# Squares summed on VectorE, a longer warm-up, and a half-used value tile in two passes

### What is the reference?

```python
D_MODEL, SEQ, CHUNK, HEAD_DIM, N_HEADS_B = 1024, 1024, 64, 64, 8
ATT_LEFT_CHUNKS = 8          # each 64-token chunk sees itself and 8 before it

def _rmsnorm(x, g):
    return x * lax.rsqrt(jnp.mean(x * x, axis=-1, keepdims=True) + EPS) * g

def _mixer_b(q, k, v, rel_bias):
    ...
    s = jnp.einsum('bnqhd,bnkhd->bhnqk', q, kb) * (HEAD_DIM ** -0.5)
    s = jnp.where(valid, s + bias, NEG_INF)
    p = jax.nn.softmax(s, axis=-1)
    return jnp.einsum('bhnqk,bnkhd->bnqhd', p, vb)

# layer 0
h = _rmsnorm(x, g_mix[0])
u_a, v_a, q_b, k_b, v_b = jnp.split(h @ w_in[0], split_pts, axis=-1)
y_a = _mixer_a(u_a, v_a, ...)              # gated MLP over blocks of 128 tokens
y_b = _mixer_b(q_b, k_b, v_b, b_rel[0])
x = x + jnp.concatenate([y_a, y_b], axis=-1) @ w_out[0]
x = x + _swiglu(_rmsnorm(x, g_ffn[0]), f_wg[0], f_wu[0], f_wd[0])
# layer 1: convolution module, SwiGLU; then the final RMS norm
```

### Which lines change?

- Sum of squares: the seven adds of a tile's squares all go to VectorE, one tile behind `x_lo`. GpSimd has none.
- `xg` is no longer multiplied out tile by tile on VectorE in the first loop, but added once from `x_hi` and `x_lo` after the keys were taken.
- Warm-up: 30 products in place of 9.
- The first value tile: VectorE copies the 64 columns of `x_hi` and of `x_lo` side by side into `x_first` (128 columns). Two products, with the high and with the low weights, replace three; rows 0 to 63 of the result are the high part, rows 64 to 127 the low part. The halo's probabilities of that chunk are turned twice, into both halves, and the product with the values sums over all 128 rows. The statistics' column for that tile is made twice, once for each half.
- Gains: only the first 8 columns of `chan` are loaded ahead of the first loop, the rest behind the fourth weight load.

```diff
@@ -63,10 +63,9 @@
 PE_TAPS = (10, 10, 12, 11, 11, 10, 14, 18)
 VE_TAPS = tuple(CONV_W - a for a in PE_TAPS)
 DIAGONALS = 64
-WARM_UP = 9
+WARM_UP = 30
 X2_STEP = 5
 HALO_BLOCK = 4
-POOL_SQUARES = NT - 2
 GROUP = 512
 GROUPS = -(-D_FF // GROUP)
 UNIT_BUFS = 6
@@ -116,6 +115,7 @@
         x_raw = put("x_raw", [P, NT, BAND], at_x_lo + 2 * BAND * 4)
         at_kt = place["now"]
         x_lo = put("x_lo", [P, NT, BAND], at_x_lo, F32R)
+        x_first = put("x_first", [P, NT, P], at_x_lo + NT * BAND * 4, F32R)
         kt = put("kt", [P, MT, BAND], at_kt)
 
         q_halo = put("q_halo", [P, HEADS, HALO])
...
@@ -375,6 +376,7 @@
             load(1)
             for i in range(2, 4):
                 load(i)
+            sp.dma_start(chan[:, NT:N_COLS], per_channel[:, NT:N_COLS]).then_inc(gains_loaded, 16)
             sp.dma_start(ws[:, :, :], w_ws).then_inc(tables_loaded, 16)
             sp.dma_start(lng[:, :], bass.AP(tensor=ln_g.tensor, offset=0, ap=[[0, P], [1, MIX]])).then_inc(tables_loaded, 16)
             sp.dma_start(lnb[:, :], bass.AP(tensor=ln_b.tensor, offset=0, ap=[[0, P], [1, MIX]])).then_inc(tables_loaded, 16)
@@ -414,12 +416,6 @@
             pool.memset(q_halo[:, :, :], 0.0).then_inc(q_cleared, 1)
             pool.memset(q_own[:, :, :], 0.0).then_inc(q_cleared, 1)
 
-            for k in range(1, POOL_SQUARES):
-                pool.wait_ge(squared, k + 1)
-                if k > 1:
-                    pool.wait_ge(band_added, k - 1)
-                pool.tensor_tensor(band_sumsq[:, :], band_sumsq[:, :], band_square[:, k % 3, :], ALU.add).then_inc(band_added, 1)
-
         @block.tensor
         def _(pe):
             def weights(i):
@@ -471,11 +467,15 @@
                 keys(0, k)
                 keys(1, k)
 
-            pe.wait_ge(band_summed, 1)
+            pe.wait_ge(band_added, NT - 1)
             for half in range(2):
                 pe.matmul(ps[:, 6 + half, 0:HALF], ones[:, :], band_sumsq[:, half * HALF:(half + 1) * HALF], start=True, stop=True)
             for t in range(VT):
                 t0 = max(P * t - CHUNK, 0)
+                if t == 0:
+                    for at in (0, CHUNK):
+                        pe.matmul(ps[at:at + CHUNK, 6, HALF:HALF + 1], band_sumsq[:, 0:CHUNK], ones[:, 0:1], start=True, stop=True)
+                    continue
                 last = pe.matmul(ps[:, 6, HALF + t:HALF + t + 1], band_sumsq[:, t0:t0 + P], ones[:, 0:1], start=True, stop=True)
             last.then_inc(stats_done, 1)
             for m in range(2, MT):
@@ -495,6 +495,13 @@
                         t0 = max(P * t - CHUNK, 0)
                         if k == 0:
                             free(n)
+                        if t == 0:
+                            if k == 0:
+                                pe.wait_ge(first_copied, 2)
+                            for i, w in enumerate((wa_hi, wa_lo)):
+                                last = pe.matmul(ps[:, bank(n), :], x_first[:, k, :], w[:, j % UNIT_BUFS_A, cols],
+                                                 start=(k == 0 and i == 0), stop=(k == NT - 1 and i == 1))
+                            continue
                         for i, (x, w) in enumerate(((x_hi, wa_hi), (x_hi, wa_lo), (x_lo, wa_hi))):
                             last = pe.matmul(ps[:, bank(n), :], x[:, k, t0:t0 + P], w[:, j % UNIT_BUFS_A, cols],
                                              start=(k == 0 and i == 0), stop=(k == NT - 1 and i == 2))
@@ -509,6 +516,7 @@
                 w = weights(Q_LOAD + m // 2)
                 if m == 0:
                     pe.wait_ge(va_gelu, 2)
+                    pe.wait_ge(xg_ready, 1)
                 at = (m % 2) * QUERIES
                 for k in range(NT):
                     last = pe.matmul(ps[:, 4 + m // 2, at:at + QUERIES], w[:, (m % 2) * D + k * P:(m % 2) * D + (k + 1) * P],
@@ -548,7 +556,8 @@
                         last = pe.transpose(ps[:, 4 + n // 4, (n % 4) * P:(n % 4 + 1) * P], p[:, n * P:(n + 1) * P], ident[:, :])
                     elif n == 4:
 
-                        last = pe.transpose(ps[0:CHUNK, 5, 0:P], p[:, 0:CHUNK], ident[:, :])
+                        for at in (0, CHUNK):
+                            last = pe.matmul(ps[at:at + CHUNK, 5, 0:P], p[:, 0:CHUNK], ident[:, :], start=True, stop=True)
                     else:
                         last = pe.transpose(ps[:, 4, n * P:(n + 1) * P], p[:, CHUNK + n * P:CHUNK + (n + 1) * P], ident[:, :])
                 last.then_inc(turned, 1)
@@ -575,8 +584,8 @@
                             last = pe.matmul(into, v_tok[:, 1 + n, m * P:(m + 1) * P],
                                              probs_t[:, u % 4, n * P + pair * HD:n * P + (pair + 1) * HD], start=(n == 0), stop=False)
                         else:
-                            last = pe.matmul(into, v_tok[0:CHUNK, 0, m * P:(m + 1) * P],
-                                             probs_t[0:CHUNK, u % 4, n * P + pair * HD:n * P + (pair + 1) * HD], start=False, stop=True)
+                            last = pe.matmul(into, v_tok[:, 0, m * P:(m + 1) * P],
+                                             probs_t[:, u % 4, n * P + pair * HD:n * P + (pair + 1) * HD], start=False, stop=True)
                 last.then_inc(pv_done, 1)
 
             def fill(s):
@@ -874,7 +883,7 @@
             def gain(name, n):
                 return chan[:, COLS[name] + n:COLS[name] + n + 1]
 
-            se.dma_start(chan[:, :], per_channel).then_inc(chan_loaded, 16)
+            se.dma_start(chan[:, 0:NT], per_channel[:, 0:NT]).then_inc(chan_loaded, 16)
 
             def high_a(j, part=slice(0, D), done=wa_hi_ready):
 
@@ -941,8 +950,8 @@
                     se.activation(probs_t[:, u % 4, :], ps[:, 4:6, :].rearrange("p a n -> p (a n)")[:, 0:KEYS], ACT.Copy
                                   ).then_inc(turned_taken, 1)
                 else:
-                    se.activation(probs_t[:, u % 4, 0:BANK], ps[:, 4, :], ACT.Copy)
-                    se.activation(probs_t[0:CHUNK, u % 4, BANK:KEYS], ps[0:CHUNK, 5, 0:P], ACT.Copy).then_inc(turned_taken, 1)
+                    se.activation(probs_t[:, u % 4, :], ps[:, 4:6, :].rearrange("p a n -> p (a n)")[:, 0:KEYS], ACT.Copy
+                                  ).then_inc(turned_taken, 1)
 
             exps(0)
             exps(1)
@@ -973,6 +982,7 @@
                 se.activation(square[:, n % 2, 0:width], xq[:, n, QUERIES - width:QUERIES], ACT.Square).then_inc(squared, 1)
 
 
+            se.wait_ge(gains_loaded, 16)
             for n in range(NT):
                 se.wait_ge(chunk_taken, chunk_at["out"] + n + 1)
                 se.activation(h_hi[:, n, :], xq[:, n, own_cols], ACT.Copy, scale=gain("g_ffn", n)).then_inc(h_hi_ready, 1)
@@ -1142,25 +1152,27 @@
 
             low_a(0, slice(0, D // 2), (first_hi_ready, 1), first_lo_ready)
             ve.wait_ge(chan_loaded, 16)
+
+            def add_band(k):
+                ve.wait_ge(squared, k + 1)
+                if k > 1:
+                    ve.wait_ge(band_added, k - 1)
+                ve.tensor_tensor(band_sumsq[:, :], band_sumsq[:, :], band_square[:, k % 3, :], ALU.add).then_inc(band_added, 1)
+
             for k in range(NT):
                 ve.wait_ge(x_hi_ready, k + 1)
                 if k >= 2:
 
                     ve.wait_ge(squared, k - 1)
-                    ve.wait_ge(xg_ready, k - 1)
+                    ve.wait_ge(x_lo_ready, k - 1)
                 ve.scalar_tensor_tensor(out=x_lo[:, k, :], in0=x_raw[:, k, :], scalar=gain("g_mix", k), in1=x_hi[:, k, :].bitcast(F32),
                                         op0=ALU.mult, op1=ALU.subtract).then_inc(x_lo_ready, 1)
-                ve.tensor_scalar(xg[:, k, :], x_raw[:, k, Q0:BAND], gain("g_mix", k), None, ALU.mult).then_inc(xg_ready, 1)
                 if k == 1:
                     low_a(1, hi=(second_hi_ready, 1), done=second_lo_ready)
                     low_a(0, slice(D // 2, D))
-
-            ve.wait_ge(squared, NT)
-            last_squares = band_square[:, POOL_SQUARES % 3, :]
-            ve.tensor_tensor(last_squares, last_squares, band_square[:, (POOL_SQUARES + 1) % 3, :], ALU.add).then_inc(last_added, 1)
-            ve.wait_ge(last_added, 1)
-            ve.wait_ge(band_added, POOL_SQUARES - 1)
-            ve.tensor_tensor(band_sumsq[:, :], band_sumsq[:, :], last_squares, ALU.add).then_inc(band_summed, 1)
+                if k >= 2:
+                    add_band(k - 1)
+            add_band(NT - 1)
             for j in range(2, 4):
                 low_a(j)
             ve.wait_ge(root_ready, 2)
@@ -1175,11 +1187,15 @@
 
             take_keys(0)
             low_a(4)
+            ve.tensor_copy(x_first[:, :, 0:CHUNK], x_hi[:, :, 0:CHUNK].bitcast(F32)).then_inc(first_copied, 1)
+            ve.tensor_copy(x_first[:, :, CHUNK:P], x_lo[:, :, 0:CHUNK].bitcast(F32)).then_inc(first_copied, 1)
             take_keys(1)
             low_a(5)
             take_keys(2)
             low_a(6)
             take_keys(3)
+
```

(9 more changed lines are left out.)

### Where does the old version spend its time?

The page is one execution under the profiler, slowest core; times in us unless marked ns, Lnnn a source line. Parts: engine busy times, 40 slices in busy tenths (PEclk is TensorE's granted clock), DMA queues, the critical chain, the costliest instruction groups (busy, mean ns, idle before and its releaser), DMA issues.

```text
span 477.2 us, 7594 instructions; the slowest of 8 cores (474.2 to 477.2 us)
## 1 busy us (share of the span) xinstructions
PE 455.1 (95%) x2955; PEld 381.2 (80%) x2955; DVE 342.7 (72%) x651; ACT 265.3 (56%) x396; POOL 13.6 (3%) x15
## 2 busy tenths in 40 slices
PE   3999999999989999999999999999989799999994
PEld 3989888888869967676787676999987577889883
DVE  0988356044563877988789744999976969997992
ACT  2942250133356767575576534544828599877972
POOL 1620000000000000000000000000000000000000
PEclk9999999999999999999999999999998899999998
DMA  7988994052200968885589999755662699999921
GB/s 201 330 222 276 316 327 145 0 168 99 88 1 2 297 231 258 275 253 188 176 257 301 342 343 312 258 187 189 196 223 84 186 295 312 331 311 319 336 117 46
DMA packets 19924, 104.94 MB, mean 220 GB/s; under 512 B 2352, under 2 KB 5296, under 8 KB 8752
## 3 DMA queue, kind: packets, MB, share of 16 engines
q1 hardware_dynamic: 19744, 104.28, 67.8%
q10 hardware_dynamic: 144, 0.17, 0.3%
HBM read 103.92 MB, written 0.52 MB: 219 GB/s over the span
## 4 chain that ended last, share of the span: by engine, by line
PE 88%; DVE 4%; ACT 2%; DMA 2%; POOL 2%; issue 1%; SPq 0%; ACTq 0%; DVEq 0%; POOLq 0%
PE ps L648 14%; PE ps L652 13%; PE ps L649 13%; PE ps L499 9%; PE ps L774 7%; PE ps L676 6%; PE ps L801 4%; PE ps L463 4%; PE ps L613 4%; DMA x_raw<-in_x_band 2%; POOL band_sumsq L421 2%; PE ps L594 2%; PE ps L514 2%; PE ps L528 1%; PE ps L661 1%; DVE w_lo L1304 1%
## 5 line engine op out<-in xcount | busy, mean ns | idle before, releaser
L1304 DVE TENSOR_TENSOR w_lo<-wring,w_hi 128x1024 fp32r<-128x1024 f32 (+1 forms) x148 | 168.0, 1162 | 27.3 <-ACT w_hi L962 24.9
L962 ACT ACTIVATE w_hi<-wring 128x1024 fp32r<-128x1024 f32 (+1 forms) x148 | 146.4, 1011 | 61.6 <-PE ps L652 53.9
L652 PE MATMUL ps<-w_hi,h_lo 128*128 128x512 f32 (+1 forms) x192 | 72.2, 376 | 2.5 <-DVE h_lo L1494 2.5
L648 PE MATMUL ps<-w_hi,h_hi 128*128 128x512 f32 (+1 forms) x192 | 74.1, 386 | 0.0
L649 PE MATMUL ps<-w_lo,h_hi 128*128 128x512 f32 (+1 forms) x192 | 72.0, 375 | 0.0
L652 PEld LDWEIGHTS ps<-w_hi,h_lo 128*128 128x128 f32 x192 | 36.5, 190 | 9.5 <-DVE h_lo L1494 3.0
L648 PEld LDWEIGHTS ps<-w_hi,h_hi 128*128 128x128 f32 x192 | 36.5, 190 | 8.8 <-issue 2.5
L649 PEld LDWEIGHTS ps<-w_lo,h_hi 128*128 128x128 f32 x192 | 36.6, 191 | 6.0
L1438 DVE SCALAR_TENSOR_TENSOR acc<-z,chan,acc 128x128 f32<-128x128 f32 x136 | 36.9, 341 | 0.0
L648 PE MATMUL ps<-w_hi,a_hi 128*128 128x512 f32 x88 | 35.2, 400 | 0.0
L649 PE MATMUL ps<-w_lo,a_hi 128*128 128x512 f32 x88 | 34.6, 393 | 0.0
(11 more groups left out here) (223 smaller groups left out, 730.4 us busy)
## 6 DMA issues: line engine op xcount, KB each, us to landing
wring<-in_w_up SPq DMA_DIRECT2D x40, 1024.0 KB, 7.7
wring<-in_w_dn SPq DMA_DIRECT2D x22, 1024.0 KB, 10.6
wring<-in_w_mix SPq DMA_DIRECT2D x13, 1024.0 KB, 16.3
wring<-in_w_conv SPq DMA_DIRECT2D x8, 1024.0 KB, 10.8
wring<-in_w_up_last SPq DMA_DIRECT2D x8, 512.0 KB, 5.8
wring<-in_w_proj SPq DMA_DIRECT2D x4, 1024.0 KB, 6.2
x_raw<-in_x_band SPq DMA_DIRECT2D x8, 352.0 KB, 9.6
bias<-in_near SPq DMA_DIRECT2D x1, 1024.0 KB, 20.3
```

The costliest lines, as they stand in the source:

```text
L648: pe.matmul(into, x_hi, w_hi[:, buf, cols], start=start, stop=False)
L652: return pe.matmul(into, x_lo, w_hi[:, buf, cols], start=False, stop=stop)
L962: se.activation(w_hi[:, buf, 0:words], unit_in(j), ACT.Copy).then_inc(hi_ready, 1)
L1304: ve.tensor_tensor(w_lo[:, buf, 0:words], unit_in(j), w_hi[:, buf, 0:words].bitcast(F32), ALU.subtract).then_inc(lo_ready, 1)
```

### How long did it take before?

| | |
|---|---|
| time, median of 3 (lowest to highest) | 478.12 us (477.67 to 507.83) |
| the profiled execution: time | 479.01 us |
| its span on the slowest core (all: 474.2 to 477.2) | 477.2 us |
| TensorE busy | 455.1 us (95%) |
| VectorE busy | 342.7 us (72%) |
| ScalarE busy | 265.3 us (56%) |
| GpSimd busy | 13.6 us (3%) |
| HBM traffic | 104.4 MB, 219 GB/s over the span |

### What was predicted before the run?

TensorE was taken to bound the first 95 us and to stay the bound: 478.1 - 3.3 (key loop: warm-up 1.5, waits 1.8) - 1.8 (value tile) + 0.3 (given back) = 473.3 us, range 471.3 to 476.3.

### What happened to the run time?

The edit saved 1.1% of the run time.

The changed kernel took 472.65 us (median of 4, 472.32 to 472.91) beside 478.24 us for the kernel before: a ratio of 0.9887 with a 95% interval of 0.9867 to 0.9906, so 4.5 to 6.4 us less. A second set of runs on another chip gave 0.9881 (0.9864 to 0.9899). The forecast was 473.3 us. One of the four executions of the kernel before, of 507.83 us, was in a slower state and is left out of the ratio.

The account below looks back on a forecast made before the run.

Parts of the forecast that it names:

- the waits: First key loop, last 36 pairs: TensorE no longer waits for `x_lo`; 13.47 us less 36 times 0.325 gives 1.8 us.
- the late gains: Gains loaded later, behind the first loop's start: said to lie in VectorE's and the queue's slack, with no time counted.
- what the value tile gives back: Extra statistics column product, a few tens of nanoseconds, and two extra small products in attention: 0.3 us lost together.
- The add itself: First key loop: one add on VectorE takes 0.89 us and fits with `x_lo` into TensorE's 1.94 us per tile.
- the small `xg` multiply: First key loop on VectorE: takes 1.75 us while GpSimd adds the squares, and TensorE waits for `x_lo` three times.
- The warm-up: Before the keys: thirty products end about 11.4 us, keys start at higher clock; first twelve pairs 5.1 us, 1.5 saved.
- The value tile: Value products: one of three dropped in eight channel tiles, 8 times 0.227 us, 1.8 us saved.
- That the sum passes to the end: Whole kernel: TensorE stays the bound after the first 95 us, so the summed gain reaches the end, 473.3 us.
- The rival: Clock stays low through warm-up until 15.7 us, keys delayed 4.2 us and begin slow: about 479.3 us; no separate chance.

### Why was the prediction right, and where it was off?

The time, 472.65 us, is 0.65 us under the 473.3 forecast and inside its range. The mechanism is in the main the one forecast, but it was forecast as a sum of independent parts, which it is not, and three terms were mis-sized: the waits, the late gains and what the value tile gives back. The main cause of the gain is that TensorE no longer waits for `x_lo` in the last six tiles of the first loop. While GpSimd added the squares, it and VectorE took turns: a tile took the 0.94 us of `x_lo` and then 1.57 us of the add, so VectorE made one `x_lo` per 2.5 us, while TensorE needs 1.94 us for a tile. With the adds on VectorE (0.88 us each) the loop ended at 26.8 us (mean of the cores) in place of 30.9. With only the squares put back on GpSimd it ended at 29.2 us and the kernel lost 2.2 to 2.5 us.

**The waits (forecast 1.8 us).** The 36 pairs of the last six tiles took 14.28 us before and 11.61 after on the mean of the cores, 2.7 us less. The forecast was read from one core, the slowest, where they took 13.47 us. On that core the clock rose latest and the first twelve pairs ended latest (18.16 us, mean 16.64), so part of the delay by GpSimd lay hidden behind its late start. The add itself was judged rightly: 0.88 us, off TensorE's path. What was read too narrowly was who is held up: the prediction named the small `xg` multiply, 1.75 us in place of 0.29. With that multiply gone and the squares on GpSimd, `x_lo` itself took 2.22 us (median) in place of 0.94. The move also set back a second limit that lay close behind: before, the last sum of squares ended at 30.54 us on the mean of the cores, 0.38 us ahead of the statistics' products that need it, and after, at 25.19 us, 1.6 us ahead.

**The warm-up (forecast 1.5 us for the first twelve pairs).** The thirteenth pair started 1.5 us earlier on the mean of the cores, as forecast, but that the size came out is in part luck: 0.6 us of it belongs to the gains below, which the forecast put at nothing. The warm-up's own worth depends on the rest: put into the kernel before by itself it gave nothing (ratio 1.0003, 0.9994 to 1.0012), since TensorE then waited for VectorE instead; taken back to 9 products in the changed kernel it cost 1.3 to 1.4 us of the loop. Its end was placed at 11.4 us, and it came at 10.6 (mean of the cores). The first `x_hi` is ready at about 9.0 us, so the warm-up overruns it. How much of that is hidden behind the wait for the second weight was not isolated; other counts of products were not tried.

**The late gains (forecast: in the slack, 0).** This step failed. Loading 4 KB in place of 168 KB ahead of the loop brought the first tile forward; putting the whole table back started the first `x_hi` 0.62 us later and moved the loop's end by 0.65 us (means of the cores, one execution of each). The prediction looked at whether the gains would come too late for their readers and not at what they kept from coming early.

**The value tile (forecast 1.8 us, less 0.3).** The part for the products was exact: from the third key group to the queries the cores took 59.17 us before and 57.36 after, 1.81 us less, eight products of 0.227 us. Of the 0.3 us to be given back, the statistics took 0.2 us, where the prediction had a few tens of nanoseconds, but attention became 0.2 us shorter (48.32 us from the queries to the output projection before, 48.11 after). The products of the halo's probabilities with the values no longer have 64-row products among those of 128 rows, which gives 0.41 and 0.52 us in the two places where they run; making the transposed probabilities twice costs 0.35 us each time. With the tile back in three products the stretch from the loop's end to the output projection was 1.8 us longer.

**That the sum passes to the end.** It did: 6.00 us at the output projection, 5.99 at the convolution module, 6.2 in the mean span, and 5.6 in the median time, whose interval (4.5 to 6.4 us) holds these. The forecast sum was 4.8; the excess is the waits (0.9 us) and what was not given back (0.3 us).

**The rival** that the clock stays low through the longer warm-up, 479.3 us, did not come about: the thirty products, sixty instructions in the profile, took 9.5 us on the slowest core, where 9.4 us would have gone on forty at the early rate of 4.21 us for eighteen. Its own terms give 479.0 us (478.1 + 4.2 - 1.8 - 1.8 + 0.3), not 479.3.

The shares can be laid out in one order: the longer warm-up alone moved the loop's end from 30.92 to 30.61 us; the gains and `xg` taken out of the loop, with the squares still on GpSimd, to 29.16; the squares on VectorE to 26.76. The share of `xg` alone was not run, and in another order the shares would differ.

### What carries over to other kernels?

Where two causes delay one loop, taking away one of them may be worth nothing, as the longer warm-up was by itself: find which engine sets the pace of a tile (here 2.52 us on VectorE beside 1.94 us on TensorE) before paying for a faster other one. An add handed to GpSimd is not free if VectorE works on SBUF operands at the same time: look for VectorE operations that end a fixed time after the GpSimd instruction, and take minima and maxima, not medians, since `x_lo` kept a median of 0.94 us while the `xg` multiply behind it carried the wait. Ask of every load in front of the first work whether its data are needed there, and read such early stretches on all cores, since the slowest one may hide a term behind a late start.

### What did the runs show of the hardware?

A VectorE operation of 0.94 us lasted up to 2.40 us beside a GpSimd add, and one of 0.29 us lasted 1.75 us. Neither is slowed in proportion: what starts while the add is under way ends 0.75 us (`x_lo`) or 0.10 us (`xg`) after the add. An `x_lo` that starts between two adds keeps its 0.94 us, and the add that begins under it ends 1.57 us after it (median). GpSimd's adds lasted 2.17 us (median) beside `x_lo` alone and 2.38 us with `xg` in the loop.

Two products of 64 rows among products of 128 rows took 0.36 us to the next instruction, where two of 128 rows took 0.22 to 0.23 us, with the same 64 columns.

The kernel before, on all 8 cores, showed a mean granted TensorE clock of 0.99 in its first profile and took 478 us. On another chip it took 489.8 us; with the longer warm-up alone, six of the eight cores there showed a granted clock of 0.81 from 381 to 385 us on, after 1.00 up to 350 us.
